# Down projections: some block products as seven for eight, with activation and weight sums on other engines

## What was changed

The two chunks of the same rows in two neighbouring units make a matrix of 2 x 2 blocks of 128 x 512, and the hidden activations for two token tiles one of 2 x 2 blocks of 128 x 128. For 6 of the 22 such pairs of each 1024 columns, the eight block products are made as seven (each of three passes), of sums and differences of blocks. GpSimd makes the four activation sums `fold_h`, VectorE the four weight sums `fold_w`; both are split into high and low parts on ScalarE and VectorE as the weights are. The chunks of two units now alternate in one order, `DOWN_ORDER`. Four banks of the second PSUM set collect products that several output blocks share; VectorE adds these up once for each 1024 columns (`sum_shares`) and adds them to each unit's sums in `bias_y`, ahead of the square and the gain. Cut to its core (the second `fold_split` is VectorE's, the first ScalarE's):

```diff
+FOLDED = (4, 7, 10, 13, 16, 19)
+FOLDS = len(FOLDED)
+PLAIN = [c for c in range(CHF) if c not in FOLDED]
+LEAD = 4, 2
+DOWN_ORDER = [(k, c) for k in range(CK) for c in PLAIN[:LEAD[k]]]
+for q, c in enumerate(FOLDED):
+    DOWN_ORDER += [(0, c), (1, c)]
+    if q < FOLDS - 1:
+        DOWN_ORDER += [(k, PLAIN[LEAD[k] + 2 * q + m]) for m in range(2) for k in range(CK)]
+DOWN_ORDER += [(k, c) for k in range(CK) for c in PLAIN[LEAD[k] + 2 * (FOLDS - 1):]]
+FOLD_AT = [DOWN_ORDER.index((0, c)) for c in FOLDED]
+DOWN_FIRST_DONE = max(i for i, (k, c) in enumerate(DOWN_ORDER) if k == 0) + 1
...
+            def fetch_down(u):
+                for i, (k, c) in enumerate(DOWN_ORDER):
+                    g = first_chunk(u) + i
+                    before = fold_at(i - RING)
+                    if before is None:
+                        sp.wait_ge(lo_ready, g - RING + 1)
+                    else:
+                        sp.wait_ge(fold_w_made, 3 * (folds_before(u) + before + 1))
+                        sp.wait_ge(lo_ready, first_chunk(u) + FOLD_AT[before] + CK)
+                    sp.dma_start(raw[:, g % RING, :], stream[first_chunk(u + k) + c]).then_inc(raw_in[g % RING], 16)
...
+            def fold_tiles(u, n):
+                q = folds_before(u) + n
+                kt = CK * FOLDED[n]
+                h11, h21 = hid_sum[:, 0, 0:P], hid_sum[:, 0, P:S]
+                h12, h22 = hid_sum[:, 1, 0:P], hid_sum[:, 1, P:S]
+                if q > 0:
+                    pool.wait_ge(fold_h_made, q)
+                nc.gpsimd.tensor_tensor(hid_sum[:], hid[:, kt:kt + CK, 0:S].bitcast(F32),
+                                        hid[:, kt:kt + CK, S:2 * S].bitcast(F32), ALU.add).then_inc(fold_h_step, 1)
+                if q > 0:
+                    pool.wait_ge(fold_used, 5 * (q - 1) + 4)
+                pool.wait_ge(fold_h_step, 3 * q + 1)
+                nc.gpsimd.tensor_tensor(fold_h[:, 0], h21, h22, ALU.add).then_inc(fold_h_step, 1)
+                nc.gpsimd.tensor_tensor(fold_h[:, 2], h11, h21, ALU.subtract)
+                pool.wait_ge(fold_h_step, 3 * q + 2)
+                nc.gpsimd.tensor_tensor(fold_h[:, 1], fold_h[:, 0], h11, ALU.subtract).then_inc(fold_h_step, 1)
+                pool.wait_ge(fold_h_step, 3 * q + 3)
+                nc.gpsimd.tensor_tensor(fold_h[:, 3], h12, fold_h[:, 1], ALU.subtract).then_inc(fold_h_made, 1)
...
+            def plain_down(u, k, c, g, first, last):
+                if last:
+                    turns = [(j, t, i) for t in range(TT) for j in range(CK) for i in range(3)]
+                else:
+                    turns = [(j, t, i) for j in range(CK) for i in range(3) for t in range(TT)]
+                if first:
+                    pe.wait_ge(evacuated, UT * (u - 1))
+                pe.wait_ge(lo_ready, g + 1)
+                for j, t, i in turns:
+                    cols = slice(j * UNIT, (j + 1) * UNIT)
+                    part = slice(S * (i == 2) + t * P, S * (i == 2) + (t + 1) * P)
+                    w = wlo if i == 1 else whi
+                    final = last and j == CK - 1 and i == 2
+                    starts = first and j == 0 and i == 0
+                    ins = mm(sets[0][:, CK * k + t, :], hid[:, CK * c + j, part], w[:, g % RING, cols], start=starts, stop=final)
+                    if final and t == 0:
+                        ins.then_inc(y_first, 1)
+                ins.then_inc(chunk_used, 1)
...
+            def folded_down(u, n, g):
+                q = folds_before(u) + n
+                kt = CK * FOLDED[n]
+                first, final = n == 0, n == FOLDS - 1
+                def product(bank, h_hi, h_lo, w_hi, w_lo, start, stop):
+                    mm(bank, h_hi, w_hi, start=start, stop=False)
+                    mm(bank, h_hi, w_lo, start=False, stop=False)
+                    return mm(bank, h_lo, w_hi, start=False, stop=stop)
+                def share(b, i, w_hi, w_lo):
+                    return product(sets[1][:, b, :], fold_h_hi[:, i], fold_h_lo[:, i], w_hi, w_lo, first, final)
+                def tile(j, t):
+                    return hid[:, kt + j, t * P:(t + 1) * P], hid[:, kt + j, S + t * P:S + (t + 1) * P]
+                a, b = g % RING, (g + 1) % RING
+                upper, lower = slice(0, UNIT), slice(UNIT, CW)
+                if first:
+                    pe.wait_ge(evacuated, UT * u)
+                    if u in (DN0 + 2, DN1 + 2):
+                        pe.wait_ge(shares_summed, 5 * (q // FOLDS))
+                pe.wait_ge(lo_ready, g + CK)
+                pe.wait_ge(fold_h_low, q + 1)
+                product(sets[0][:, 2, :], fold_h_hi[:, 3], fold_h_lo[:, 3], whi[:, b, lower], wlo[:, b, lower],
+                        False, False).then_inc(fold_used, 1)
+                pe.wait_ge(fold_w_low, 2 * q + 1)
+                share(3, 2, fold_w_hi[:, 1], fold_w_lo[:, 1]).then_inc(fold_used, 1)
+                share(2, 0, fold_w_hi[:, 0], fold_w_lo[:, 0]).then_inc(fold_used, 1)
+                pe.wait_ge(fold_w_low, 2 * q + 2)
+                share(1, 1, fold_w_hi[:, 2], fold_w_lo[:, 2]).then_inc(fold_used, 1)
+                product(sets[0][:, 1, :], *tile(1, 1), fold_w_hi[:, 3], fold_w_lo[:, 3], False, False).then_inc(fold_used, 1)
+                product(sets[1][:, 0, :], *tile(0, 0), whi[:, a, upper], wlo[:, a, upper], first, final)
+                product(sets[0][:, 0, :], *tile(1, 0), whi[:, a, lower], wlo[:, a, lower], False, False).then_inc(chunk_used, CK)
...
+            def fold_split(u, n):
+                q = folds_before(u) + n
+                g = first_chunk(u) + FOLD_AT[n]
+                a, b = g % RING, (g + 1) % RING
+                act.wait_ge(fold_h_made, q + 1)
+                A(fold_h_hi[:], fold_h[:], ACT.Copy).then_inc(fold_h_high, 1)
+                if n > 0:
+                    split(g - CK)
+                    split(g - 1)
+                act.wait_ge(fold_w_made, 3 * q + 1)
+                A(fold_w_hi[:, 0:2], fold_w[:, 0:2], ACT.Copy).then_inc(fold_w_high, 1)
+                act.wait_ge(raw_in[a], 16 * (g // RING + 1))
+                act.wait_ge(raw_in[b], 16 * ((g + 1) // RING + 1))
+                act.wait_ge(chunk_used, g - RING + CK)
+                A(whi[:, b, UNIT:CW], raw[:, b, UNIT:CW], ACT.Copy)
+                A(whi[:, a, :], raw[:, a, :], ACT.Copy).then_inc(hi_ready, CK)
+                act.wait_ge(fold_w_made, 3 * q + 3)
+                A(fold_w_hi[:, 2:4], fold_w[:, 2:4], ACT.Copy).then_inc(fold_w_high, 1)
+                split(g + CK)
+                split(g + CK + 1)
...
+                biased = O0 <= u < O0 + 4 or is_down(u)
...
+            def fold_split(u, n):
+                q = folds_before(u) + n
+                g = first_chunk(u) + FOLD_AT[n]
+                a, b = g % RING, (g + 1) % RING
+                w11, w21 = raw[:, a, 0:UNIT], raw[:, a, UNIT:CW]
+                quarters = raw[:, a:a + CK, :].rearrange("p s (j f) -> p (s j) f", j=CK)
+                dve.wait_ge(raw_in[a], 16 * (g // RING + 1))
+                dve.wait_ge(raw_in[b], 16 * ((g + 1) // RING + 1))
+                if q > 0:
+                    dve.wait_ge(fold_used, 5 * (q - 1) + 3)
+                V.tensor_tensor(fold_w[:, 0:2], quarters[:, 2:4], quarters[:, 0:3:2], ALU.subtract).then_inc(fold_w_made, 1)
+                dve.wait_ge(fold_h_high, q + 1)
+                V.tensor_tensor(fold_h_lo[:], fold_h[:], fold_h_hi[:].bitcast(F32), ALU.subtract).then_inc(fold_h_low, 1)
+                if n > 0:
+                    split(g - CK)
+                if q > 0:
+                    dve.wait_ge(fold_used, 5 * q)
+                dve.wait_ge(fold_w_made, 3 * q + 1)
+                V.tensor_tensor(fold_w[:, 2], fold_w[:, 1], w11, ALU.add).then_inc(fold_w_made, 1)
+                if n > 0:
+                    split(g - 1)
+                dve.wait_ge(fold_w_made, 3 * q + 2)
+                V.tensor_tensor(fold_w[:, 3], w21, fold_w[:, 2], ALU.subtract).then_inc(fold_w_made, 1)
+                dve.wait_ge(fold_w_high, 2 * q + 1)
+                V.tensor_tensor(fold_w_lo[:, 0:2], fold_w[:, 0:2], fold_w_hi[:, 0:2].bitcast(F32), ALU.subtract).then_inc(fold_w_low, 1)
+                dve.wait_ge(hi_ready, g + CK)
+                V.tensor_tensor(wlo[:, b, UNIT:CW], raw[:, b, UNIT:CW], whi[:, b, UNIT:CW].bitcast(F32), ALU.subtract)
+                V.tensor_tensor(wlo[:, a, :], raw[:, a, :], whi[:, a, :].bitcast(F32), ALU.subtract).then_inc(lo_ready, CK)
+                dve.wait_ge(fold_w_high, 2 * q + 2)
+                V.tensor_tensor(fold_w_lo[:, 2:4], fold_w[:, 2:4], fold_w_hi[:, 2:4].bitcast(F32), ALU.subtract).then_inc(fold_w_low, 1)
+                split(g + CK)
+                split(g + CK + 1)
+            def sum_shares(u):
+                k = 0 if u in (DN0, DN1) else 2
+                done = 5 * (folds_before(u) // FOLDS)
+                def part(k, t):
+                    return y[:, CK * k:CK * (k + 1), t, :]
+                def share(b):
```

(153 more changed lines are left out.)

8 lines of the change are left out of this document (3 added, 5 removed).

## What the kernel has to compute

```python
D_MODEL = 2048
SEQ = 256
D_FF = 5632
...
def conv_ffn(h, w_gate, w_up, conv_w, conv_b, w_down):
    a = causal_dwconv(h @ w_gate, conv_w, conv_b)
    return (jax.nn.silu(a) * (h @ w_up)) @ w_down
...
        x = x + rmsnorm(mix, g[1])
        h = rmsnorm(x, g[2])
        x = x + rmsnorm(conv_ffn(h, ffn_w_gate[i], ffn_w_up[i], ffn_conv_w[i], ffn_conv_b[i], ffn_w_down[i]), g[3])
```

## Where the time went without the edit

| | |
|---|---|
| median of 3 runs | 2114.88 us (2114.56 to 2115.57) |
| span of the profiled execution | 2113.3 us |
| TensorE matmuls, busy | 2104.6 us (100% of the span) |
| TensorE weight loads, busy | 1803.3 us (85%) |
| VectorE, busy | 1336.3 us (63%) |
| ScalarE, busy | 1064.2 us (50%) |
| GpSimd, busy | 286.4 us (14%) |
| granted TensorE clock, mean | 1.000 of full speed |
| HBM, mean | 180 GB/s |

### Its profile

One profiled execution on the slowest core, in us unless ns is written; L12 is line 12 of the kernel. 1 busy time (PEld: TensorE's weight loads), 2 busy tenths in 40 slices (PEclk: granted clock), 3 DMA queues, 4 the chain that ended last, 5 costly groups with the idle time before them and its releaser, 6 DMA issues.

```text
span 2113.3 us, 34635 instructions
## 1 busy us (share of the span) xinstructions
PE 2104.6 (100%) x12177; PEld 1803.3 (85%) x12177; DVE 1336.3 (63%) x2048; ACT 1064.2 (50%) x1627; POOL 286.4 (14%) x461
## 2 busy tenths in 40 slices
PE   9999999999999999999999999999999999999999
PEld 9987888888888888888999977888888888888887
DVE  7665676766766754445876654576766767754444
ACT  6675554444444444434666776554444444444443
POOL 4452000000000000000065773000000000000000
PEclk9999999999999999999999999999999999999999
DMA  7444455555565565554773334455565565565554
GB/s 256 151 159 154 166 194 194 181 191 187 172 204 181 187 213 187 188 188 155 235 251 121 101 111 135 155 200 189 179 193 184 180 199 186 182 215 190 188 187 133
DMA packets 111008, 381.42 MB, mean 180 GB/s; under 512 B 14194, under 2 KB 18754, under 8 KB 110402
## 3 DMA queue, kind: packets, MB, share of 16 engines
q1 hardware_dynamic: 108466, 373.63, 53.6%
q10 hardware_dynamic: 2448, 6.53, 0.9%
HBM read 377.97 MB, written 2.14 MB: 180 GB/s over the span
## 4 chain that ended last, share of the span: by engine, by line
PE 97%; DVE 1%; ACT 1%; DMA 0%; issue 0%; ACTq 0%; DVEq 0%
PE set L764 32%; PE set L842 30%; PE set L768 16%; PE set L1058 10%; PE set L1132 2%; PE set L900 1%; PE set L1106 1%; PE set L1154 1%; PE set L932 1%; PE set L1108 1%; PE set L1156 0%; PE set L974 0%; DVE wlo L1851 0%; PE set L1222 0%; PE set L1223 0%; DMA raw<-in_stream 0%
## 5 line engine op out<-in xcount | busy, mean ns | idle before, releaser
L1851 DVE TENSOR_TENSOR wlo<-raw,whi 128x1024 fp32r<-128x1024 f32 x703 | 859.9, 1233 | 560.1 <-ACT whi L1389 558.3
L1389 ACT ACTIVATE whi<-raw 128x1024 fp32r<-128x1024 f32 x703 | 736.9, 1056 | 725.8 <-PE set L768 351.2
L764 PE MATMUL set<-hs,whi 128*128 128x512 f32 x2896 | 952.7, 395 | 0.6 <-ACT whi L1487 0.3
L768 PE MATMUL set<-hs,wlo 128*128 128x256 f32 x2896 | 681.9, 281 | 0.0
L768 PEld LDWEIGHTS set<-hs,wlo 128*128 128x128 f32 x2896 | 534.8, 188 | 60.0 <-DVE wlo L1851 0.2
L764 PEld LDWEIGHTS set<-hs,whi 128*128 128x128 f32 x2896 | 497.2, 189 | 69.8 <-issue 0.8
L842 PE MATMUL set<-whi,hid 128*128 128x512 f32 x1360 | 374.6, 395 | 0.0
L842 PEld LDWEIGHTS set<-whi,hid 128*128 128x128 f32 x1360 | 255.1, 188 | 63.6 <-DVE wlo L1851 0.6
L842 PE MATMUL set<-wlo,hid 128*128 128x512 f32 x680 | 215.8, 395 | 0.0
L1058 PE MATMUL set<-hs,whi 128*128 128x256 f32 x1280 | 213.3, 286 | 0.3 <-DVE wlo L1851 0.3
L1058 PEld LDWEIGHTS set<-hs,whi 128*128 128x128 f32 x1280 | 176.6, 189 | 3.0 <-DVE wlo L1851 1.1
(11 more groups left out here) (219 smaller groups left out, 1449.0 us busy)
## 6 DMA issues: line engine op xcount, KB each, us to landing
raw<-in_stream SPq DMA_DIRECT2D x703, 512.0 KB, 3.4
gain_rows<-rows ACTq DMA_DIRECT2D x4, 1024.0 KB, 5.9
xT<-in_x SPq DMA_DIRECT2D x8, 256.0 KB, 7.7
out_y<-out_f SPq DMA_DIRECT2D x8, 256.0 KB, 2.4
bo_rows<-rows ACTq DMA_DIRECT2D x1, 768.0 KB, 9.1
wg_raw<-in_w_gates ACTq DMA_DIRECT2D x1, 768.0 KB, 4.6
raw<-in_stream SPq DMA_DIRECT2D x2, 256.0 KB, 4.3
bo_last<-rows ACTq DMA_DIRECT2D x1, 256.0 KB, 11.7
```

The costliest lines, as they stand in the source:

```text
L764: return mm(sets[set_of(u)][:, t, 0:2 * w], whi[:, slot, cols], r, start=first, stop=final)
L768: return mm(sets[set_of(u)][:, t, w:2 * w], wlo[:, slot, cols], r[:, 0:w], start=False, stop=False)
L1389: A(whi[:, slot, :], raw[:, slot, :], ACT.Copy).then_inc(hi_ready, 1)
L1851: V.tensor_tensor(wlo[:, slot, :], raw[:, slot, :], whi[:, slot, :].bitcast(F32), ALU.subtract).then_inc(lo_ready, 1)
```

## Timing with the edit

Change in run time: +0.18%.

The changed kernel takes 2118.84 us (median; 2117.04 to 2120.35), the kernel before, run beside it, 2114.73 us. The ratio is 1.0018, with a 95% interval of 1.0012 to 1.0024: slower by 4.1 us, where 11 us less were forecast. The profiled execution of the changed kernel took 2118.97 us and spans 2117.2 us.

What follows compares the result with a forecast made beforehand. The prediction took TensorE to bound the kernel, busy for the whole span: 2114.9 - 16.8 (dropped products) + 3 (waits in rounds) + 2 (layer ends) = 2103 us, stated as 2103.5 us, between 2098 and 2112.

Steps and rivals of the forecast that it cites:

- 72 products of 0.233 us leave TensorE, 16.8 us: Down projections: 24 folded pairs of chunks take 21 products each instead of 24, so 16.8 us come off TensorE.
- GpSimd's sums have no price in these rows, but nothing waits for them closely: Folds of the down projections: GpSimd's activation sums were given no time, as nothing was expected to wait closely for them.
- the loop of fetch and VectorE is as long as TensorE's round of 16.1 us: Between folds: VectorE's 12.5 us, a 3.4 us fetch and 0.2 us make about 16.1 us, equal to TensorE's round.
- The 3 us put on TensorE's waits over 20 rounds: Rounds between folds: overlapping transfers or a slower operation make TensorE wait a few tenths per round, 3 us over 20 rounds.
- the ends of the layers cost 2 us: Layer ends: the square of y waits for a 0.688 us VectorE addition and transposes come later, 2 us for both layers.
- The way to the slower side that was named: Inner rounds: GpSimd's and VectorE's additions delay each other, loop 17.2 us, 22 us given back, 2122 us; chance of slower 0.07.

## Looking back

### Why the prediction was wrong

The main cause: the change takes 16.8 us of products away from TensorE, but the new operands come late, and the waits and the slower clock behind them take back 20.5 us, at two places that partly cover each other. A fold here is one pair of weight chunks made as seven block products for eight. One place is the first fold of each layer, which waits 4.06 us for its operands and then runs at a granted clock of 0.50: 12.4 us for both layers. The other is the loop of weight fetch and VectorE between folds, 5.2 us. With VectorE's next split (the low part of a plain chunk's weights) moved ahead of its wait for the fetch, the kernel took 2113.8 us instead of 2118.8; with the first fold of each layer put two chunks later, 2113.6 us; with both, 2103.1 us, against 2114.7 us before the change. Alone, each gives back 5 us and leaves the kernel outside the forecast range of 2098 to 2112 us; together they give back 15.7 us, and the time is close to the 2103.5 us that were forecast.

- **That 72 products of 0.233 us leave TensorE, 16.8 us: right.** In a stage of 36 fewer products, the starts without the waits are 8.5 us shorter (from 246.6 to 238.0 us in the first layer of the kernel with the split moved).
- **"GpSimd's sums have no price in these rows, but nothing waits for them closely": this step failed.** The sum put nothing on GpSimd's four activation sums; it looked at the steady round and not at the start, where it cost 12.4 us. The sums can begin only when the layer's last hidden block is done, and TensorE by then has used up more than half of the six plain chunks ahead of that fold. A chain followed that took 12.3 us (1867.07 to 1879.4 us in the second layer): GpSimd's five operations, rounding on ScalarE, and VectorE's queue behind it. The wait is 8.1 us for both layers, and the slow clock behind it 4.3 us more. With four of the five GpSimd operations left out there, the wait fell from 4.06 to 2.4 us, so they are 1.6 us of it. The other 2.4 us are, by that trace and not by a run that separates them, VectorE held up by GpSimd's next sum (some 1.4 us) and what VectorE and ScalarE had to do anyway (about 1 us). With the fold put two chunks later the wait was 0.5 to 0.9 us and the clock stayed at 1.00.
- **That the loop of fetch and VectorE is as long as TensorE's round of 16.1 us: right in kind; its size was too small.** The loop took 16.4 us. That it came so near is luck in part, since two errors cancel: the fetch of the fold's second chunk took 4.7 us where 3.4 were taken, and VectorE's twelve operations 11.7 us where 12.5 were taken. The 3 us put on TensorE's waits over 20 rounds measured 5.2 us, and 10.5 us once the pause at the first fold was gone. Taking one split (1.22 us) out of the loop removed these waits altogether.
- **That the ends of the layers cost 2 us: right.** The last products, between which the norm's transposes stand, wait 1.0 us longer, and from the last product to the end of the span it is 10.4 us in place of 9.3 us (2117.2 - 2106.8, against 2113.3 - 2104.0).
- **The way to the slower side that was named, GpSimd and VectorE holding each other up in every round, 2122 us, came near the measured time by luck.** They do hold each other up, but in the main where both work at once, at the start of each layer. In the rounds the same additions take 0.46 us, in VectorE's idle time, and a round took 16.4 us and not the 17.2 us of that forecast.

The sum as it came out, from the trace: 16.8 us saved; lost 8.1 at the first folds, 4.3 to the clock, 5.2 in the rounds, 0.9 at the layer's fifth chunk, just after its hidden blocks, 2.0 at the ends, 20.5 us together; 3.7 us slower, and the spans differ by 3.9 us (2117.2 - 2113.3).

### What to carry to other kernels

Work that is taken off the bounding engine pays only if its new operands are early at the first use as well as in the steady round, so work out the first use from the moment the last input exists. In a ring, a wait placed at the head of an in-order engine joins the fetch time to all work queued behind it; putting work that is already ready ahead of that wait shortened the loop here at no cost. Two waits in a row can hide each other: taking one away returned a third of what both together did here (5 of 15.7 us), so try both before giving either up.

### What was not expected of the hardware

- GpSimd and VectorE additions with both inputs in SBUF held each other up. A 128x128 addition on GpSimd took 0.46 us alone and 1.25 to 1.44 us beside VectorE; VectorE's 128x512 subtraction beside a GpSimd addition took 1.23 us, otherwise 0.68 us. The Trainium skill, "SBUF — State Buffer", section "SBUF: two separate sides", says that a VectorE operation with two SBUF inputs and a GpSimd operation that reads SBUF contend for one shared port pair, and that the one that comes second "fully blocks". The trace agrees: beside a GpSimd addition of 128x512, which takes 1.30 us alone, two VectorE splits took 3.73 us in place of 2.35 us, 1.38 us more.
- TensorE's clock fell to 1.2 GHz behind a single wait of 4.06 us, and also behind one of 2.4 us (with one GpSimd addition in place of five, 0.88 and 0.89 granted in the 14 and 15 us around the first folds); with waits of 0.5 to 0.9 us there (first fold two chunks later) it stayed at 1.00. The length of the wait alone did not decide it: behind the same wait of 3.09 us near the second layer's end it stayed at 1.00 with the folds of both pairs of units two chunks later, and was down with the split moved besides (first and second row; the 3 us behind the wait):

```profile
2103.50:2106.50 3.00, 3.00 (x18) 2.29 (x18) 2.71 (x7) 1.20 (x2) 0.00 (x0) 1.00 0.19 56
2095.60:2098.60 3.00, 3.00 (x12) 2.47 (x13) 2.48 (x6) 0.60 (x1) 0.00 (x0) 0.51 0.12 37
```

- A fetch of 512 KB that landed in a median of 3.3 us before (1900 to 2080 us) took 4.2 us in the changed kernel, with 64 fetches in that stretch in both, and 3.7 us once the split was moved. The chain's fetch of a fold's second chunk, issued just behind another, took 4.7 us.
